# Prompt attention: the probabilities are normalised by GpSimd, one operation for each unit, instead of by VectorE, one for each head

## The edit

VectorE keeps the addition of the sink (swa) and the inversion of the sums, and raises a new semaphore `inv_ok` behind the inversion. GpSimd waits for it, multiplies all heads of the unit in one `tensor_tensor` whose second operand is the inverse, broadcast along the keys, and raises `norm_ok`, for which TensorE's transposes wait. GpSimd's copies of the padded queries for tile t+2 now stand in the same loop, behind the unit that is the last of that kind in tile t.

```diff
-DVE_CHAIN = 9 + 2 * NT + (NATTN + 2 * NSWA) + (2 * NI + 4)
+DVE_CHAIN = 9 + 2 * NT + 2 * NSWA + (2 * NI + 4)
...
+        inv_ok = signal("sums_inverted", NATTN)
...
-                for t in range(2, NPT):
-                    pool.wait_ge(sc_mm.sem, sc_mm.at(l, scores_behind("fox", t - 2)))
-                    pad_queries(qzf, qkTf, fox_planes, t)
-                    pool.wait_ge(sc_mm.sem, sc_mm.at(l, scores_behind("swa", t - 2)))
-                    pad_queries(qzs, qkTs, swa_planes, t)
+                pool.wait_ge(qz_ok.sem, qz_ok.at(l, 4))
+                for u, n in ATTN.items():
+                    kind, t, _, heads = UNITS[u]
+                    w = len(key_blocks(u)) * P
+                    pool.wait_ge(inv_ok.sem, inv_ok.at(l, n + 1))
+                    probs = pbuf[n % 4][:, 0:heads * w].rearrange("p (g n) -> p g n", g=heads)
+                    nc.gpsimd.tensor_tensor(probs, probs, rinv[:, n % 4, 0:heads].unsqueeze(2).broadcast_to([P, heads, w]),
+                                            ALU.mult).then_inc(norm_ok.sem, 1)
+                    if kind != "mla" and t + 2 < NPT and u + 1 == scores_behind(kind, t):
+                        pool.wait_ge(norm_ok.sem, norm_ok.at(l, n + 1))
+                        if kind == "fox":
+                            pad_queries(qzf, qkTf, fox_planes, t + 2)
+                        else:
+                            pad_queries(qzs, qkTs, swa_planes, t + 2)
+                        pool.wait_ge(qz_ok.sem, qz_ok.at(l, 2 * t + (5 if kind == "fox" else 6)))
...
-                        chain.link(nc.vector.reciprocal(inv, sums))
-                        for g in range(heads):
-                            probs = pbuf[n % 4][:, g * w:(g + 1) * w]
-                            last = nc.vector.tensor_scalar(probs, probs, inv[:, g:g + 1], None, ALU.mult)
-                        last.then_inc(norm_ok.sem, 1)
+                        nc.vector.reciprocal(inv, sums).then_inc(inv_ok.sem, 1)
```

## The computation

```python
logits = jnp.einsum('bqhd,bkhd->bhqk', q, k) * scale        # + forget bias, or relative bias
p = jax.nn.softmax(jnp.where(mask, logits, NEG_INF), axis=-1)
return jnp.einsum('bhqk,bkhd->bqhd', p, v)
```

## The kernel as it stood

| | before |
|---|---|
| median of 3 runs | 2857.41 us (2855.22 to 2858.92) |
| profiled execution, own time | 2855.53 us |
| its span | 2853.7 us |
| TensorE matmul busy | 2737.4 us (96%) |
| TensorE weight load busy | 2212.7 us (78%) |
| VectorE busy | 1750.5 us (61%) |
| ScalarE busy | 1069.6 us (37%) |
| GpSimd busy | 1037.9 us (36%) |
| transposes of the probabilities, L2245, both layers | 984 matmuls, 140.0 us |

### Profiler output for the unedited kernel

How to read it: one execution, slowest core, us unless ns; L and a number is a source line. 1 busy time by engine, 2 the same in 40 slices (tenths; PEclk the granted TensorE clock), 3 DMA queues, 4 the chain that set the end, 5 groups by cost and what they waited for, 6 DMA issues and landing times.

```text
span 2853.7 us, 39612 instructions
## 1 busy us (share of the span) xinstructions
PE 2737.4 (96%) x14966; PEld 2212.7 (78%) x14966; DVE 1750.5 (61%) x2216; ACT 1069.6 (37%) x1968; POOL 1037.9 (36%) x574
## 2 busy tenths in 40 slices
PE   8998999899999999999999989998999999999997
PEld 6986666787888887888779766667878888878886
DVE  4036776634564559888740367775356554688887
ACT  4225544423333332333332355444243233333333
POOL 1111000014544456767511200000145444567666
PEclk9999999999999999999999999999999999999999
DMA  4211001332333346343132200013323434653441
GB/s 142 63 30 53 18 17 44 134 133 96 122 130 131 147 174 244 132 142 127 64 113 65 56 17 17 17 44 134 137 92 133 152 116 144 240 191 129 138 148 74
DMA packets 164242, 306.91 MB, mean 108 GB/s; under 512 B 24688, under 2 KB 90384, under 8 KB 164112
## 3 DMA queue, kind: packets, MB, share of 16 engines
q1 hardware_dynamic: 160800, 301.75, 30.3%
q10 hardware_dynamic: 3312, 3.41, 0.4%
HBM read 207.40 MB, written 97.72 MB: 107 GB/s over the span
## 4 chain that ended last, share of the span: by engine, by line
PE 84%; DVE 8%; issue 3%; ACT 2%; DMA 1%; POOL 1%; SPq 0%; DVEq 0%; ACTq 0%; POOLq 0%
PE ps L2544 7%; PE ps L2548 7%; PE ps L2546 7%; PE ps L2454 7%; PE ps L2455 7%; PE ps L2456 7%; PE ps L2215 6%; PE ps L2067 5%; PE ps L2065 5%; PE ps L2066 5%; PE ps L2245 4%; PE ps L2268 4%; PE ps L2330 1%; PE ps L2184 1%; PE ps L2399 1%
## 5 line engine op out<-in xcount | busy, mean ns | idle before, releaser
L2544 PE MATMUL ps<-wq_hi,sa_hi 128*128 128x512 f32 x896 | 350.1, 391 | 5.2 <-DVE x L1999 5.2
L2548 PE MATMUL ps<-wq_hi,sa_lo 128*128 128x512 f32 x896 | 349.7, 390 | 0.0
L2546 PE MATMUL ps<-wq_lo,sa_hi 128*128 128x512 f32 x896 | 349.7, 390 | 0.0
L967 POOL TENSOR_TENSOR w_lo<-w_raw,w_hi 128x1024 fp32r<-128x1024 f32 (+2 forms) x32 | 70.2, 2195 | 646.8 <-ACT w_hi L1145 646.8
L1937 DVE TENSOR_TENSOR sa_lo<-ra,sa_hi 128x1024 fp32r<-128x1024 f32 x112 | 284.7, 2544 | 23.4 <-ACT sa_hi L1431 23.4
L1999 DVE TENSOR_TENSOR x<-ps,x 128x1024 f32<-128x1024 f32 x224 | 264.2, 1212 | 56.2 <-PE ps L2548 50.5
L1042 POOL TENSOR_TENSOR wq_lo<-wsum,wq_hi 128x1024 fp32r<-128x1024 f32 x64 | 157.3, 2459 | 291.0 <-ACT wq_hi L1411 291.0
L2065 PE MATMUL ps<-w_hi,hT_hi 128*128 128x512 f32 (+2 forms) x672 | 248.7, 370 | 0.0
L2067 PE MATMUL ps<-w_hi,hT_lo 128*128 128x512 f32 (+2 forms) x672 | 246.3, 366 | 0.0
L2066 PE MATMUL ps<-w_lo,hT_hi 128*128 128x512 f32 (+2 forms) x672 | 245.3, 365 | 0.0
L1929 DVE TENSOR_TENSOR cq<-ps,cq 128x1024 f32<-128x1024 f32 x48 | 58.7, 1222 | 286.3 <-ACT cq L1472 244.2
(11 more groups left out here) (324 smaller groups left out, 6274.6 us busy)
## 6 DMA issues: line engine op xcount, KB each, us to landing
ra<-hidden_scratch SPq DMA_DIRECT2D x112, 512.0 KB, 3.3
hidden_scratch<-cq SPq DMA_DIRECT2D x94, 512.0 KB, 2.7
rq<-in_w_up_dram SPq DMA_DIRECT2D x64, 512.0 KB, 3.9
rq<-in_w_down_dram SPq DMA_DIRECT2D x64, 512.0 KB, 4.3
residual_scratch<-x SPq DMA_DIRECT2D x27, 512.0 KB, 3.1
x<-residual_scratch SPq DMA_DIRECT2D x27, 512.0 KB, 7.6
x<-in_x_prompt_dram SPq DMA_DIRECT2D x16, 512.0 KB, 7.5
w_raw<-in_w_in_dram SPq DMA_DIRECT2D x16, 512.0 KB, 4.3
```

The lines of the kernel that those rows point to most:

```text
L2544: pe.matmul(out, ah[:, k, :], bh[:, k * 512:(k + 1) * 512], start=new and k == 0, stop=False, skip_group_check=True)
L2546: pe.matmul(out, ah[:, k, :], bl[:, k * 512:(k + 1) * 512], start=False, stop=False, skip_group_check=True)
L2548: last = pe.matmul(out, al[:, k, :], bh[:, k * 512:(k + 1) * 512], start=False, stop=final and k == 1, skip_group_check=True)
```

## Timing with the edit

The kernel now needs 2.3% more time.

The changed kernel took 2923.95 us (median of 4 runs, 2921.18 to 2926.48) against 2856.31 us for the kernel before on the same chip: a ratio of 1.0234, 95% interval 1.0221 to 1.0247. That is 67.6 us more. The profiled span grew from 2853.7 to 2919.4 us.

A forecast was written before the change was run, and what follows sets the result against it. TensorE sets the time in prompt attention, every second step bound by the loop through the multiplication. Adding 64 us for tiles 4 to 7 and taking 3 off for tiles 0 to 3 gave 2918 us, range 2892 to 2942 us.

The forecast's parts named there:

- The short step: Tile 6 step without values product, set by the loop through the multiplication: grows 1.45 us, from 2.23 to 3.7 us.
- The long step: Step after the short one, with the values product: stays at 4.14 us and still covers the longer loop.
- Tiles 4 to 7: Attention query tiles with 6 short steps each, all growing: 32 us more a layer, 64 us for two.
- Tiles 0 to 3: Attention query tiles where every step has its values product: a few us either way, 3 us taken off.
- The freed time of VectorE: In attention, brings nothing: VectorE's inversion waits for the copy and the copy for the transposes, so no earlier start.
- The other side: Attention: freed VectorE time advances maxima and exponentials, GpSimd fits the lag, waits partly vanish; near 2835 us; faster 0.03.

## Afterwards

### Why the prediction was right, and which steps of it failed

**The main cause.** The kernel became 67.6 us slower because the multiplication of the probabilities stands in a loop that paces TensorE, and GpSimd takes 1.89 us for 1,024 columns where VectorE took 0.754 us. TensorE transposes a unit, VectorE copies the first chunk, only then inverts the next unit's sums, and TensorE can't go on before that unit's probabilities are multiplied. Its matmuls' wait for the multiplication grew from 22.0 to 86.5 us. With GpSimd's operation cut to half of the columns (1.04 us), so that half of the normalising is left out but all handovers are kept, the kernel took 2863.8 us, 5.6 us over the kernel before.

**Not in proportion.** For 1,024 columns the multiplication became 0.29 us longer with half of the columns on GpSimd, 0.47 us longer with VectorE working on two tensors, and 1.14 us longer in the change. The kernels lost 5.6, 15.5 and 67.6 us, that is 20, 33 and 59 us for each microsecond. In many steps TensorE's own work hides the first part. In one of tile 7 in the first layer (496.22 to 498.87 in the kernel before) the starts of two transposes lie 2.65 us apart there and 2.64 us with half of the columns, but 3.48 us in the change.

**The short step: right mechanism, length mis-sized.** The prediction took a step of tile 6 without a values product from 2.23 to 3.7 us, by an operation of 2.1 us for 896 columns. The step measured 3.27 us, since the operation took 1.68 us. The estimate came from a subtraction of two full tensors (2378 ns for 1,024 columns); the multiplication whose second operand is broadcast took 1892 ns. The handover was put at 0.05 us, and 1.54 against 1.49 us from the transposes' start to that of the multiplication bears it out. The prediction also said that the loop set the length of this step in the kernel before. There only the weight load waited (0.36 us). The matmuls had no idle time, and the transposes' lie 2.33 us apart, about as long as the loop:

```profile
442.87 0.98 PE L2245 MATMUL ps<-identF,pbuf 128*128 128x128 f32 x7
...
445.20 0.93 PE L2245 MATMUL ps<-identF,pbuf 128*128 128x128 f32 x7
```

**The long step: right in tile 6, not everywhere.** The one read, with a values product, was to stay at 4.14 us, and measured 4.10 us. Others grew, as the next paragraphs show.

**Tiles 4 to 7: too high in sum, and counted on the wrong steps.** The prediction took six steps a tile to grow by the full amount, those behind the first head of each pair, and got 32 us a layer. The stores of the tiles show 24.8 and 25.7 us. With the measured lengths of the operation its formula gives (1.138 + 0.993 + 0.846 + 0.699) x 6 = 22.1 us, and 1.0 us for 24 handovers of 0.04 us. That this comes near is luck in the count. Measured from one start of transposes to the next, only 12 of these 24 steps of the first layer grew by 0.5 us or more, and together the 24 gave 10.8 us. Some have no transposes behind them that could wait, because a unit that projects or rotates queries comes next; one in each of tiles 4 to 6 contains the projection of the next tile's queries, which is long enough to cover the loop. Steps behind the query units, which have no values product either, grew by 6.1 us, and steps with a values product by 7.9 us. Of these, 1.6 us are the last values product of the layer: it came behind 2.39 us of idle matmuls, and took 3.54 us instead of 1.97 us, with a granted clock of 0.57 of full speed (547 to 551 us) where it was 1.00 before. Two steps of tile 4 show it, the first without and the second with a values product. Before, the first starts at 366.83:

```profile
370.01 0.71 PE L2245 MATMUL ps<-identF,pbuf 128*128 128x128 f32 x5
...
373.91 0.77 PE L2245 MATMUL ps<-identF,pbuf 128*128 128x128 f32 x5 [0.60 <-DVE pbuf L1717]
```

And after:

```profile
377.58 0.77 PE L2252 MATMUL ps<-identF,pbuf 128*128 128x128 f32 x5
...
380.77 0.71 PE L2252 MATMUL ps<-identF,pbuf 128*128 128x128 f32 x5
...
385.41 0.77 PE L2252 MATMUL ps<-identF,pbuf 128*128 128x128 f32 x5 [1.34 <-POOL pbuf L1027]
```

The first went from 3.18 to 3.19 us, the second from 3.90 to 4.64 us.

**Tiles 0 to 3: the step that failed.** The prediction held that there every step has its values product and so covers the loop, and took 3 us off. The two traces show 7.3 and 7.6 us more in the two layers, and with GpSimd multiplying in these tiles alone the kernel took 2871.3 us, 13.1 us over the kernel before. Both halves of the premise were wrong. The units that project and rotate the queries have no values, so some steps behind them are short in these tiles too; in the first layer they give 3.2 of the 7.3 us. In the kernel after, two transposes in tile 2 start 3.13 us apart with no values product between them, where it was 2.32 us before:

```profile
292.88 0.86 PEld L2252 LDWEIGHTS ps<-identF,pbuf 128*128 128x128 f32 x8 [1.35 <-POOL pbuf L1027]
...
296.01 0.64 PEld L2252 LDWEIGHTS ps<-identF,pbuf 128*128 128x128 f32 x6 [1.35 <-POOL pbuf L1027]
```

The other 4.1 us come from steps that do have a values product, which didn't cover the longer operation. One in tile 3, from 335.82 to 339.98, took 4.16 us where it had taken 3.18 us:

```profile
337.98 1.09 PE L2275 MATMUL ps<-ptb,Vm 128*64 128x128 f32 x16
339.98 1.09 PE L2252 MATMUL ps<-identF,pbuf 128*128 128x128 f32 x8 [0.90 <-POOL pbuf L1027]
```

Below tile 4 the operation grew too: for a unit of two heads of 512 columns VectorE's two multiplications took 2 x 0.483 us, GpSimd's one 1.89 us. Up to tile 3's store (240 to 340 us before, 240 to 346 us after) TensorE's matmuls waited 5.3 and 12.3 us for the multiplication, a growth near what these tiles lost:

```profile
PE ps L2245 <- DVE pbuf L1717: 5.3, 5, 2.0
```

```profile
PE ps L2252 <- POOL pbuf L1027: 12.3, 12, 1.9
```

So the predicted 2918 us lay near the measured 2924 us partly by luck. Two errors of size cancelled, 64 us for tiles 4 to 7 that were 50, and -3 us for tiles 0 to 3 that were +15, and within tiles 4 to 7 the steps that grew were about as many as those counted, but to a good part other ones.

**The freed time of VectorE: right.** It was to bring nothing, since in the changed kernel the inversion waits for the copy and the copy for the transposes. VectorE's wait in front of its copies, in the attention of the first layer, grew instead. The rows are the kernel before's, and then the kernel after's (count, busy us, mean ns, idle before):

```profile
L1705 DVE COPY ptb<-ps 128x512 f32<-128x512 f32 x72 | 49.5, 688 | 25.3 <-PE ps L2245 25.0
```

```profile
L1716 DVE COPY ptb<-ps 128x512 f32<-128x512 f32 x72 | 49.7, 691 | 65.7 <-PE ps L2252 65.3
```

The same rows speak against contention between the engines in this stage: the copy took 688 ns before and 691 ns in the changed kernel, where GpSimd multiplies in the same stage, and none of GpSimd's multiplications took more than 1.895 us. The Trainium skill ("GPSIMD Engine Reference", 1. Specifications) names as contending with GpSimd those VectorE instructions that run in a two-port mode or take two inputs from SBUF, and by "VectorE: DVE Perf Modes" ("Why PSUM operands drop a tier"), also of the Trainium skill, a copy out of PSUM doesn't run in that mode. The rows on the copy agree. The other case shows in the MLP of the kernel before, where VectorE subtracts two tensors in SBUF: 512 columns took 0.68 us while GpSimd was idle, and 2.63 us while it worked on two tensors of its own:

```profile
1066.59 0.68 DVE L1937 TENSOR_TENSOR sas_lo<-ras,sas_hi 128x512 fp32r<-128x512 f32 x1
```

```profile
1199.78 2.39 POOL L1056 TENSOR_TENSOR bsum<-rq,rq 128x1024 f32<-128x1024 f32 x1
1200.10 2.63 DVE L1937 TENSOR_TENSOR sas_lo<-ras,sas_hi 128x512 fp32r<-128x512 f32 x1
```

**The other side.** The way to a faster kernel was that GpSimd's work would fit in the pipeline's lag. It doesn't as long as the inversion stands behind the copy. With VectorE inverting ahead of its copies, the changed kernel took 2876.0 us, 50 of the 68 us less. With that and only half of the columns multiplied, which leaves half of the normalising out, it took 2843.7 us, 14 us under the kernel before. With VectorE doing the inversion and the multiplication ahead of the copies, and GpSimd nothing new, it took 2854.1 us, 3.8 us less than the kernel before.

**Engine or length?** With VectorE multiplying all heads in one operation on two tensors, 1225 ns for 1,024 columns, the kernel took 2873.6 us, 15.5 us more with no GpSimd in it. The Trainium skill ("VectorE: DVE Perf Modes", "The perf-mode tier table") has float32 `tensor_scalar` from SBUF in a mode of twice the rate of `tensor_tensor`, with times for 2,048 elements; here, at 1,024 columns, 754 and 1225 ns are a factor of 1.6. It also advises VectorE for elementwise work of two inputs, with GpSimd about two times slower ("GPSIMD Engine Reference", 4.1 Engine selection); here GpSimd took 2.5 times VectorE's `tensor_scalar` (1892 / 754) and 1.5 times its `tensor_tensor` (1892 / 1225).

### What to carry to other kernels

Before work is moved from a busy engine to an idle one, find the loop in which it stands: here the freed engine's work had to wait for the same loop, and the longer operation counted. What releases an operation in its engine's program order matters as much as its length; moving one short inversion ahead of a copy was worth 50 us with GpSimd (from 67.6 to 17.8 us over the kernel before). When steps are sorted into those that cover a wait and those that don't, compare for each what TensorE has to do in it with the length of the loop, in every tile. Here the mere presence of a values product was a poor guide in both directions.

### What the runs showed that was not expected

GpSimd's multiplication by a broadcast operand took 1892 ns for 1,024 columns and 1039 ns for 512, that is 1.67 ns for each further column, whereas its operations on two full tensors of 1,024 columns took 2378 to 3390 ns, as a mean by line. The subtraction that the prediction scaled from lay at the low end (2378 ns before, 2419 ns after).

One operation on GpSimd cost almost nothing in handover: 0.08 us from the inversion's end to its start (464.83 to 464.91), where VectorE itself had 0.04 us (444.32 to 444.36).
